# Moving two thirds of an adaLN weight product out of a decoder step's first stage, one Trainium2 core

## What was changed

`modulate` keeps the first 8 of the 24 blocks. The other 16 are summed later as plain fp32 products, 16 matmuls of 512 columns a block with the 9 columns of `c_silu` stationary (`ada_rows`), without high and low parts:

- 4 blocks in `attend_sample`: half a block in each of the 8 sequences, ahead of `values`, loaded in quarters of 1 MB;
- 4 blocks in the first block of `s5_layer`, ahead of `find_taps(0)`, in halves of 2 MB that lie in `y_loc` (now 128 partitions high);
- 8 blocks in its second block, ahead of `carry(0)`, in halves that lie in `w_glu`; so the load of `w_glu` now follows the last of them.

ScalarE copies each summed row (9 x 512) out of PSUM and stores it in DRAM. `merge_and_query` loads the rows (9 x 8192), TensorE turns them with 64 transposes, and VectorE adds the bias in one instruction. `c_silu` and the identity stay allocated throughout, and the second `set_constants` goes.

```diff
+KH = KC // 2
+NA_ALL = NMOD * P // WB
+NA_FIRST = 2 * KC * P // WB
+NA_SAMPLE = DB // 2
+NA_SETUP = 4
+NA_CARRY = NA_ALL - NA_FIRST - NA_SAMPLE - NA_SETUP
...
+def ada_rows(pe, out, S, raw, f, parts=2):
+
+    ks = KC // parts
+    for k in range(ks):
+        mm = pe.matmul(out, S["c_silu"][:, f * ks + k, :], raw[:, k, :], start=(f == 0 and k == 0),
+                       stop=(f == parts - 1 and k == ks - 1))
+    return mm
...
+def ada_source(I, n, f, parts=2):
+
+    return I["w_ada"].rearrange("b p (f n) -> b f p n", f=parts)[bass.ds(n, 1), f].rearrange("b p n -> (b p) n")
...
-        NA = NMOD * P // WB // 2
+        NA = NA_FIRST // 2
...
+            def load_ada(i, u):
+                for f in range(2):
+                    if not (isinstance(i, int) and u == 0):
+                        sp.wait_ge(ada_used[f], 2 * i + u)
+                    sp.dma_start(ada[f][:].rearrange("p k c -> p (k c)"), ada_source(I, NA_FIRST + i, 2 * u + f, 4)
+                                 ).then_inc(ada_in[f], 16)
...
             with sp.Fori(1, DB // 2) as i:
                 for u in range(2):
+                    if u == 0:
+                        load_ada(i - 1, 1)
+                    else:
+                        load_ada(i, 0)
                     sp.wait_ge(kt_turned, 2 * i + u - 1)
                     sp.sem_inc(held_sp, 1)
                     load(2 * i + u, u, k_pg, "cache_k", k_in)
...
+            def store_row(i):
+                act.wait_ge(ada_used[1], 2 * i + 2)
+                act.wait_ge(row_out, 16 * i)
+                act.activation(row[:], ps_row[0:NC_, :], ACT.Copy).then_inc(row_copied, 1)
+                act.wait_ge(row_copied, i + 1)
+                act.sem_inc(held_act, 1)
+                act.dma_start(ada_target(S, i), row[:]).then_inc(row_out, 16)
...
+            def more_rows(i, u):
+                if u == 0:
+                    pe.wait_ge(row_copied, i)
+                for f in range(2):
+                    pe.wait_ge(ada_in[f], 32 * i + 16 * u + 16)
+                    ada_rows(pe, ps_row[0:NC_, :], S, ada[f], 2 * u + f, 4).then_inc(ada_used[f], 1)
...
                     scores(b, u)
                     turn_keys(b + 1, 1 - u, i + 1 + u)
+                    more_rows(i, u)
                     values(b, u, i + 1)
...
+                sp.wait_ge(par_in, 80)
+                sp.wait_ge(b_in, 64)
+                for i in range(NA_SETUP):
+                    for f in range(2):
+                        if i:
+                            sp.wait_ge(ada_used[f], i)
+                        sp.dma_start(ada[f].rearrange("p k c -> p (k c)"),
+                                     ada_source(I, NA_FIRST + NA_SAMPLE + i, f)).then_inc(ada_in[f], 16)
...
+                for i in range(NA_SETUP):
+                    act.wait_ge(ada_used[1], i + 1)
+                    if i >= 2:
+                        act.wait_ge(row_out[i % 2], 16 * (i // 2))
+                    act.activation(row[i % 2][:], ps_row[i], ACT.Copy).then_inc(row_copied, 1)
+                    act.wait_ge(row_copied, i + 1)
+                    act.dma_start(ada_target(S, NA_SAMPLE + i), row[i % 2][:]).then_inc(row_out[i % 2], 16)
...
+                for i in range(NA_SETUP):
+                    for f in range(2):
+                        pe.wait_ge(ada_in[f], 16 * i + 16)
+                        ada_rows(pe, ps_row[i], S, ada[f], f).then_inc(ada_used[f], 1)
+                pe.wait_ge(row_copied, NA_SETUP)
                 find_taps(0)
...
-                sp.dma_start(w_glu[:], I["w_glu"].rearrange("(k p) n -> p k n", p=P)).then_inc(w_in, 16)
                 for u in range(2):
                     sp.dma_start(o_st[u][:].rearrange("p g x -> p (g x)"), o_dram[u]).then_inc(o_in[u], 16)
+                for i in range(NA_CARRY):
+                    for f in range(2):
+                        if i:
+                            sp.wait_ge(ada_used[f], i)
+                        sp.dma_start(ada[f].rearrange("p k c -> p (k c)"),
+                                     ada_source(I, NA_ALL - NA_CARRY + i, f)).then_inc(ada_in[f], 16)
+                for f in range(2):
+                    sp.wait_ge(ada_used[f], NA_CARRY)
+                sp.dma_start(w_glu[:], I["w_glu"].rearrange("(k p) n -> p k n", p=P)).then_inc(w_in, 16)
...
+                def store_row(i):
+                    act.wait_ge(ada_used[1], i + 1)
+                    if i >= 2:
+                        act.wait_ge(row_out[i % 2], 16 * (i // 2))
+                    act.activation(row[i % 2], ps_row[i % 4], ACT.Copy).then_inc(row_copied, 1)
+                    act.wait_ge(row_copied, i + 1)
+                    act.dma_start(ada_target(S, NA_SAMPLE + NA_SETUP + i), row[i % 2]).then_inc(row_out[i % 2], 16)
+
+                per = NCK // 2 // NA_CARRY
+                for n in range(NA_CARRY):
+                    with act.Fori(per * n, per * n + per) as i:
+                        for u in range(2):
+                            for f in range(2):
+                                act.wait_ge(state_done[f], 2 * i + u + 1)
+                            act.activation(prev[:, bass.ds(2 * i + u, 1), :].rearrange("p k g -> p (k g)"),
+                                           state[u][:, 0, :], ACT.Copy).then_inc(prev_done, 1)
+                    if n >= 2:
+                        store_row(n - 2)
...
                 stage_prev(0, 0)
+                store_row(NA_CARRY - 2)
+                store_row(NA_CARRY - 1)
...
+                for i in range(NA_CARRY):
+                    if i >= 4:
+                        pe.wait_ge(row_copied, i - 3)
+                    for f in range(2):
+                        pe.wait_ge(ada_in[f], 16 * i + 16)
+                        ada_rows(pe, ps_row[i % 4], S, ada[f], f).then_inc(ada_used[f], 1)
                 carry(0, 0, 1)
...
+            sp.dma_start(rows, S["ada_dram"]).then_inc(rows_in, 16)
+            sp.dma_start(b_ada[:], I["b_adaT"]).then_inc(rows_in, 16)
...
+            pe.wait_ge(rows_in, 32)
+            for j in range(NR):
+                mm = pe.transpose(ps_mod[:, j // (NR // 2), j % (NR // 2), :], rows[:, j * P:(j + 1) * P],
+                                  C["ident"][0:NC_, 0:NC_])
+            mm.then_inc(mod_turned, 1)
...
+            dve.wait_ge(mod_turned, 1)
+            dve.tensor_tensor(mod[:, 2 * KC:NMOD, :].rearrange("p (a j) r -> p a j r", a=2), ps_mod,
+                              bc(b_ada[:, 2 * KC:NMOD].rearrange("p (a j) -> p a j", a=2), 3, [P, 2, NR // 2, NC_]),
+                              ALU.add).then_inc(mod_done, 1)
+            dve.wait_ge(mod_done, 1)
...
-                stage(nc, set_constants, *args)```

On TensorE, in the loop over sequences of `attend_sample`, these rows stood between a sequence's scores and its values (`ps_k` takes turned keys, `ps_t_s` turned probabilities, `ps_o_s` the output):

```order
L873 MATMUL ps_s_s<-k_t,q_blk 64x320 x8
L859 ISA
L864 MATMUL ps_k<-ident_a,k_pg 128x128 x16
L879 REGISTER_ALU
L881 MATMUL ps_t_s<-ident_a,prob_s 128x64
L882 MATMUL ps_t_s<-ident_a,prob_s 128x64
L883 MATMUL ps_t_s<-ident_a,prob_s 64x64
```

More of the change, by code:

```diff
@@ L739, in attend_sample @@
         ps_o = ps("ps_o_s", [P, 512])
-        ps_fk = [ps_s, ps("ps_x_s", [P, 512])]
+        ps_row = ps("ps_x_s", [P, 512])
+        ps_fk = [ps_s, ps_row]
+        ada = [sb(f"ada_s{f}", [P, KH // 2, WB]) for f in range(2)]
+        row = sb("ada_row_s", [NC_, WB])
+        ada_in, ada_used = ([sem(f"{n}{f}") for f in range(2)] for n in ("ada_s_in", "ada_s_used"))
+        row_copied, row_out = sem("ada_row_s_copied"), sem("ada_row_s_out")
         pages_in, consts_in, lf_in = sem("pages_in"), sem("consts_s_in"), sem("lf_in")
@@ L1043, in s5_layer @@
             ps_a, ps_b, ps_m, ps_e = (ps(n, [P, 2, 512]) for n in ("ps_a", "ps_b", "ps_m", "ps_e"))
+            ps_row = [bank[0:NC_, r, :] for bank in (ps_b, ps_e) for r in range(2)]
+            ada = [y_all[:].rearrange("p g q -> p (g q)")[:, f * KH * WB:(f + 1) * KH * WB]
+                   .rearrange("p (k c) -> p k c", k=KH) for f in range(2)]
+            row = [sb(f"ada_row_5{u}", [NC_, WB]) for u in range(2)]
+            ada_in, ada_used = ([sem(f"{n}{f}") for f in range(2)] for n in ("ada_5_in", "ada_5_used"))
+            row_copied, row_out = sem("ada_row_5_copied"), [sem(f"ada_row_5_out{u}") for u in range(2)]
             par_in, b_in, h0_in = sem("par_in"), sem("b_in"), sem("h0_in")
@@ L1112, in _ @@
                                    ps_a[0:CK, :, :], ACT.Copy).then_inc(yl_copied, 1)
+                for u in range(2):
+                    act.wait_ge(row_out[u], 16 * (NA_SETUP // 2))
             @block.tensor
@@ L1331, in s5_layer @@
             ps_g = [ps(f"ps_g{u}", [P, 2, 512]) for u in range(2)]
+            ps_row = [bank[0:NC_, r, :] for bank in ps_g for r in range(2)]
+            ada = [w_glu[:].rearrange("p k n -> p (k n)")[:, f * KH * WB:(f + 1) * KH * WB]
```

(8 more changed lines are left out.)

48 lines of the change are left out of this document (33 added, 15 removed).

## The computation

```python
def ada_modulation(c, w_ada, b_ada):          # c: 9 conditioning rows, w_ada: 2048 x 12288
    return jnp.split(jax.nn.silu(c) @ w_ada + b_ada, N_MOD, axis=-1)

shift1, scale1, gate1, shift2, scale2, gate2 = ada_modulation(c, w_ada, b_ada)
h = modulate(rms_norm(x, g_norm1), shift1, scale1)
q, k, v, logf, u = mixer_projections(h, w_in, b_forget)
att = attend(q, k, v, logf)                   # sample tokens also attend to 256 cached ones
ssm = s5_branch(u, ...)                       # 64 groups, complex diagonal states
x = x + gate1 * (concat(rms_norm(att), rms_norm(ssm)) @ w_out)
h = modulate(rms_norm(x, g_norm2), shift2, scale2)
x = x + gate2 * peer_ffn(h, ...)
```

## The kernel as it stood

| | |
|---|---|
| three runs | 4918.85, 4927.88, 4928.19 us (median 4927.88) |
| the profiled execution | 4920.85 us |
| its span, first to last instruction | 4919.1 us |
| TensorE busy | 3941.5 us, 80% |
| VectorE, ScalarE, GpSimd busy | 3144.8, 1440.9, 903.3 us |
| mean granted TensorE clock | 0.887 |
| HBM read, written | 927.71, 63.75 MB |

### Profiler output for the unedited kernel

One profiled execution on the slowest core, in us unless ns is written; L12 is line 12 of the kernel. 1 busy time (PEld: TensorE's weight loads), 2 busy tenths in 40 slices (PEclk: granted clock), 3 DMA queues, 4 the chain that ended last, 5 costly groups with the idle time before them and its releaser, 6 DMA issues. The chain is left out here.

```text
span 4919.1 us, 61593 instructions
## 1 busy us (share of the span) xinstructions
PE 3941.5 (80%) x22943; PEld 3658.9 (74%) x22943; DVE 3144.8 (64%) x4915; ACT 1440.9 (29%) x1737; POOL 903.3 (18%) x572
## 2 busy tenths in 40 slices
PE   4666999685536697954527999999999999999996
PEld 2225999463525696953427999999999999999996
DVE  4664211514674323239998877888887778888885
ACT  4553111300213213115732322222232222222222
POOL 0000000001620000004423322222332223223230
PEclk8888999766668898976768999999999999999998
DMA  6771222121221324231218888888888788888883
GB/s 244 307 307 61 78 84 90 53 77 55 45 62 43 142 81 147 105 134 60 109 54 332 326 300 316 309 308 303 330 311 301 300 304 331 307 312 321 305 328 140
DMA packets 267296, 998.77 MB, mean 203 GB/s; under 512 B 27650, under 2 KB 109954, under 8 KB 201042
## 3 DMA queue, kind: packets, MB, share of 16 engines
q1 hardware_dynamic: 206562, 590.73, 34.1%
q0 software_dynamic: 56096, 404.84, 20.5%
q10 hardware_dynamic: 4432, 0.20, 0.1%
HBM read 927.71 MB, written 63.75 MB: 202 GB/s over the span
## 5 line engine op out<-in xcount | busy, mean ns | idle before, releaser
L2374 PE MATMUL ps_u<-hd_hi,u_hi 128*128 128x384 f32 x2048 | 703.0, 343 | 140.3 <-DVE u_lo L2278 100.9
L2375 PE MATMUL ps_u<-hd_lo,u_hi 128*128 128x384 f32 x2048 | 699.4, 342 | 19.6 <-issue 19.6
L2376 PE MATMUL ps_u<-hd_hi,u_lo 128*128 128x384 f32 x2048 | 698.6, 341 | 0.0
L2374 PE MATMUL ps_v<-w_hi,v_hi 128*128 128x384 f32 x2048 | 686.9, 335 | 12.1 <-DVE v_lo L2336 8.0
L2376 PE MATMUL ps_v<-w_hi,v_lo 128*128 128x384 f32 x2048 | 686.3, 335 | 0.0
L2375 PE MATMUL ps_v<-w_lo,v_hi 128*128 128x384 f32 x2048 | 686.2, 335 | 0.0
L2374 PEld LDWEIGHTS ps_u<-hd_hi,u_hi 128*128 128x128 f32 x2048 | 396.5, 194 | 145.8 <-DVE u_lo L2278 92.8
L2229 POOL DMA_INDIRECT gath_row<-in_peer_v,slot_e x192 | 337.5, 1758 | 712.0 <-DVE acc_tok L2313 520.4
L2313 DVE SCALAR_TENSOR_TENSOR acc_tok<-gath_row,gath_coef,acc_tok 128x2048 f32<-128x2048 f32 x192 | 450.1, 2344 | 8.3 <-DMA gath_row<-in_peer_v,slot_e 6.3
L2229 POOL DMA_INDIRECT gath_row<-in_peer_u,slot_e x192 | 298.1, 1553 | 850.1 <-DVE gath_row L2295 657.7
L2286 DVE TENSOR_TENSOR acc<-ps_v,acc 128x384 f32<-128x384 f32 x512 | 279.7, 552 | 260.6 <-PE ps_v L2376 260.5
(11 more groups left out here) (383 smaller groups left out, 6674.7 us busy)
## 6 DMA issues: line engine op xcount, KB each, us to landing
raw_u<-in_uT SPq DMA_DIRECT2D x256, 512.0 KB
raw_v<-in_v_blk SPq DMA_DIRECT2D x256, 512.0 KB, 6.1
qkvu<-in_w_ada SPq DMA_DIRECT2D x48, 2048.0 KB, 8.1
w_raw<-in_w_in SPq DMA_DIRECT2D x32, 1024.0 KB
wo_raw<-in_w_out_q SPq DMA_DIRECT2D x32, 1024.0 KB, 4.9
gates_scratch<-gate_blk SPq DMA_DIRECT2D x12, 2048.0 KB, 6.3
gates<-gates_scratch SPq DMA_DIRECT2D x32, 768.0 KB, 11.4
x<-in_xT SPq DMA_DIRECT2D x2, 4608.0 KB
```

Of the source, the lines that this page charges most:

```text
L2374: pe.matmul(out, w_h, m_h, start=start, stop=False)
L2375: pe.matmul(out, w_h, m_l, start=False, stop=False)
L2376: return pe.matmul(out, w_l, m_h, start=False, stop=stop)
```

## On the chip

New time over old: 0.9779, so faster.

| | before | after |
|---|---|---|
| median (4 runs each, same chip) | 4926.13 us (4918.85 to 4928.19) | 4816.1 us (4811.6 to 4820.03) |
| the profiled execution, its span | 4920.85, 4919.1 us | 4812.44, 4810.4 us |
| TensorE, VectorE, ScalarE busy | 3941.5, 3144.8, 1440.9 us | 4010.9, 2998.2, 1326.1 us |

The ratio is **0.9779, 95% interval 0.9762 to 0.9796**: faster. The forecast was 4807 us, range 4778 to 4860.

A forecast was written before the change was run, and what follows sets the result against it. First stage bound by the ScalarE-VectorE-TensorE loop, sample attention by TensorE, with holes in the S5 layer. -218.2 + 31 + 35 + 35 + 2 - 2 = -117 us gives 4804, with half the median's 7 us offset 4807; range 4778 to 4860.

The forecast's parts named there:

- The first stage: In modulate, 16 blocks leave at a pace of 13.64 us each: -218.2 us.
- The price of a matmul: A plain fp32 matmul of 512 columns in the moved rows: 0.862 us at full clock, 1.70 us at 1.2 GHz.
- The rival of a low clock in the rows: Moved rows at 1.70 us a matmul: everywhere, about 5020 us, chance 4%; in the samples only, 4869 us, 12%.
- The sample attention: Four blocks in attend_sample: 55.2 us of rows, less 16.6 of waits and 8 of clock gain, +31 us.
- the waits of 16.6 us: In attend_sample, TensorE's waits for normalised probabilities, summed over eight samples; rows would fill them, saving 16.6 us.
- The S5 start: Four blocks ahead of `find_taps(0)`, 14.4 us a block, set slightly by loads: +35 us.
- the fit that the prediction cites: DMA time for S5 loads: 2.0 us plus bytes over 436 GB/s, 6.8 us for 2 MB; forecast about 6 us less.
- The recurrence: Eight blocks ahead of `carry(0)`: +29 us, plus +6 us for `o_st` queued behind `w_glu`; together +35 us.
- ScalarE held by its stores: Rival: six row stores in the recurrence delay ScalarE's copies, `carry(0)` at 1593 instead of 1541, +52, 4859 us; chance 8%.
- Merge and constants: Two more loads ahead of merge's mixed inputs, about +2 us; second constants go, -2 us.
- the 2 of the sum: In merge, two more loads ahead of the mixed inputs: about +2 us.
- The break-even of the first rival: All rows at low clock, chance 4%: costs 256 p - 130 reach 218 at p = 1.36 us a matmul; beyond, the change loses.

The follow-up runs named there:

- after_shift: The changed kernel with 60 already satisfied waits (30 instructions) ahead of TensorE's loop in the experts stage; median 4725.12 us.
- loads-only kernel: The changed kernel with one of 8 matmuls per half block in the recurrence's rows, all loads kept; 10.9 us a block against 14.67.
- combined: The changed kernel, 16 blocks, with S5 quarter loads in four places, `w_glu` in pieces, merge's rows behind its inputs, 60 waits ahead of the experts loop; 4693.52 us.

## Looking back

### Why the prediction was right, and where it was off

- **The first stage, -218.2**: measured -217.7. The price of a block, read from two starts 22 blocks apart, holds at every share: 54.9 / 4 = 13.7, 55.4 / 4 = 13.9, 110.0 / 8 = 13.8 and 163.8 / 12 = 13.7 us.
- **The price of a matmul, 0.862 us at full clock**: 0.88 (7.03 / 8). The rival of a low clock in the rows did not happen; in the recurrence the granted clock is 0.94.
- **The sample attention, +31**: +24.3. The rows took 8 x 7.03 = 56.2 us as priced, and the waits of 16.6 us went. The mis-sized term is the clock that they give to the work behind them: TensorE's busy time grew by 209.62 - 170.44 = 39.2 us, so 17.0 us came back, where I took 8. The rest is a first wait 1.7 us longer: 39.2 - 16.6 + 1.7 = 24.3. It is no fixed number: the same stage takes 263.3 us in `after_shift`, with a granted clock of 0.71 where this trace has 0.76, and 226.7, 228.2 and 217.9 us in three kernels without rows. At 0.71 it would have cost +36.6, above the forecast. What decides the clock there stays open.
- **The S5 start, +35**: +35.1. First product 17.9 us into the layer (18.4 forecast). A block took 14.96 us, not 14.4: the three behind the first took (1064.85 - 1019.98) / 3. Loads of this size land in a median of 7.4 us in modulate and the recurrence, as taken (the fit that the prediction cites is for DMAs that GpSimd issues, these are SP's); waits of 0.4 to 1.5 us ahead of most halves were more than the 0.1 in the sum.
- **The recurrence, +35**: +37.3, of it 131.0 - 101.3 = 29.7 up to `carry(0)` (29 forecast) and 7.6 behind it, where 6 were forecast for `o_st` behind `w_glu` on SP's queue. The wait is at the very place, 7.03 us. With `w_glu` in pieces behind the `o_st` loads the wait is gone, which confirms it.
- **ScalarE held by its stores**: did not happen. In the loads-only kernel, with all its stores in place, `carry(0)` starts 1359.34 - 1255.78 = 103.6 us into the block, 2.3 us later than the 101.3 of before; the rows cover that.
- **Merge and constants, 0**: +5.4. Two of the kernels here with the same merge but fewer rows read -3.5 and -3.2 against before, and the kernel before with only a shifted loop reads 522.7 instead of 527.7 us. What the trace does show is later inputs: ScalarE's first work comes 20.1 us into the stage, 14.8 before, so the two loads ahead cost 5.3 us there, not the 2 of the sum. Yet `combined`, with its first work at 16.8 us, has a stage of 528.5 us against the 529.1 of `after_shift`. So the stage varies by more than the term, and I can't call the 5.4 a cost.
- **The break-even of the first rival**: the parts add up to 256 p - 122.4, not - 130, so the change would lose from 1.33 us a matmul on, not 1.36. With 0.88 it gives 103 us, and the three places cost 96.7.
- **What the prediction did not have**: the loop in `experts`. It cost 89 us before and 97 us after, so that it cancelled; had the change put TensorE's loop 30 instructions further on, as `after_shift` has it, it would have gained those 97 us as well, nearly as much as the 109 that it gained, and my sum would have missed them. The reasoning was right for its parts; that the remainder was silent was luck.

### What to carry to other kernels

Price moved work by its place: a hole takes blocks until it is full (here some 2 at the S5 start and 6 in the recurrence), and beyond that each costs 15.4 us (30.7 / 2), more than the 13.7 that it saves, so a share is chosen by the hole, and the price at the edge is read with a kernel that moves fewer. Before believing a difference, split it by stage; one in a stage that the change doesn't touch is a finding of its own. When TensorE's loop body is long, look at the page's instruction queue: many more transfers (161 here) than the program has blocks (45) mean that a loop is fetched again at each turn, and a few instructions ahead of it may be worth more than the edit under study.

### What the runs showed of the hardware

- TensorE's program comes in transfers of 16.4 KB. A loop body of 1565 is not fetched again when it touches 7 blocks of 256 (nine kernels, from places 17 to 214 of its block), and is fetched again, 9 transfers and 6.8 to 7.5 us a turn, when it touches 8 (four kernels, from 242, 245 and 248). The labels of the compiled program do not count, and in these programs a block begins 194 past a multiple of 256.
- A plain fp32 matmul of 9 x 512 takes 0.88 us in a dense run, and the loads of 2 MB halves alone, two at a time, 5.45 us a half.
- The same sample stage takes 251.0 us in one trace and 263.3 in another with the same instructions, at granted clocks of 0.76 and 0.71.
